# Ring of six places for each table and eight query-weight blocks kept per layer, in a one-core decoder kernel

### What is the reference?

```python
def peer_ffn(hn, w_q, subkeys, u, v):          # hn: 16 + 256 tokens of 1024
    q = (xt @ w_q).reshape(n, PEER_HEADS, 2, PEER_HALF)   # w_q: 1024 x 2048
    s = jnp.einsum('nhcd,ckd->nhck', q, subkeys)
    ...                                        # two top-16 lists, then top 16 of the 256 sums
        u_sel = u[ic]                          # 128 rows of 1024 for each token
        v_sel = v[ic]
        act = jax.nn.gelu(jnp.einsum('cd,ced->ce', xc, u_sel), approximate=False) * gc
        return jnp.einsum('ce,ced->cd', act, v_sel)

for layer in range(2):
    h = h + (dsa_attention if layer == 0 else stick_breaking_attention)(...)
    h = h + peer_ffn(rms_norm(h, ffn_norm[layer]), ...)
```

### What does the change do?

The ring is now six places for U rows (0 to 5) and six for V rows (8 to 13). Its places 6, 7, 14 and 15 hold query-weight blocks. Eight blocks of each layer's query weights, not four, are loaded once and stand for the second tile: in layer 0 six of them outside `weight_blocks`, in layer 1 seven. Four blocks fewer a layer are loaded. The step from which U rows use the extra places moves from 400 to 402, since it has to be a multiple of the ring's length. The two stretches in which the kept blocks' places are waited for stand before the first of them, which is now block 9 or 10 of the 16, not 13 or 14 (counted from 0, blocks 8 to 15 are kept).

```diff
--- before.py
+++ after.py
@@ -38,12 +38,12 @@
 TAKEN_BELOW = -3.2e38
 
 WB = 6
-RING = 8
+RING = 6
 LAG = 13
 
 TAIL = (9, 11, 13, 15)
 
-U_FROM, V_FROM = 400, 384
+U_FROM, V_FROM = 402, 384
 
 XC = META + P
 
@@ -202,7 +202,7 @@
         s_rope = sem("s_rope")
         s_win = [sem(f"s_win{c}") for c in range(8)]
         s_wb = [sem(f"s_wb{k}") for k in range(WB)]
-        s_kept = {(l, k): sem(f"s_kept{l}{k}") for l in range(2) for k in range(2 + l)}
+        s_kept = {(l, k): sem(f"s_kept{l}{k}") for l in range(2) for k in range(6 + l)}
         s_wbu = sem("s_wbu")
         s_wqu = sem("s_wqu")
         s_h0 = sem("s_h0")
@@ -318,12 +318,14 @@
 
 
         KEPT_IN, KEPT_FROM = {}, {}
-        for _l, _kept in ((0, (q_t[1][:, :], x2_t[:, 0:D])), (1, (hx[:, 0, :], XR[:, 0, :], q_t[1][:, :]))):
+        SPARE = tuple(ring[:, k, :] for k in (6, 7, 14, 15))
+        for _l, _kept in ((0, (q_t[1][:, :], x2_t[:, 0:D]) + SPARE), (1, (hx[:, 0, :], XR[:, 0, :], q_t[1][:, :]) + SPARE)):
             _first, _second = STEPS[_l, 1] + (8 if _l == 0 else 20), STEPS[_l, 2] + (8 if _l == 0 else 20)
-            for _k in range(4):
-                KEPT_FROM[_second + 12 + _k] = _first + 12 + _k
-                if _k < len(_kept):
-                    KEPT_IN[_first + 12 + _k] = _kept[_k], s_kept[_l, _k]
+            for _k in range(8):
+                KEPT_FROM[_second + 8 + _k] = _first + 8 + _k
+                if _k >= 8 - len(_kept):
+                    _j = _k - 8 + len(_kept)
+                    KEPT_IN[_first + 8 + _k] = _kept[_j], s_kept[_l, _j]
         BLOCKS, loads, slots = [], {}, [(-1, k) for k in range(WB)]
         for _b in range(len(STREAM)):
             if _b in KEPT_FROM:
@@ -439,7 +441,7 @@
             return place_of(r, 0, U_FROM, U_LATE, s_lu)
 
         def v_place(r):
-            return place_of(r, RING, V_FROM, V_LATE, s_lv)
+            return place_of(r, 8, V_FROM, V_LATE, s_lv)
 
         ENDS = {7: (0, 1), 8: (0, 0), 16: (0, 2), 24: (1, 1), 32: (1, 2)}
 
@@ -549,6 +551,7 @@
                     sp.wait_ge(s_pv, 2 * ATT[1, 1] + 2)
                     sp.wait_ge(s_xh, NORM["b", 0] + 1)
                     sp.wait_ge(s_dots, 16 * 9)
+                    sp.wait_ge(s_wbu, STEPS[0, 2] + 24)
 
             for b, (kind, m) in enumerate(STREAM):
                 if b in KEPT_FROM:
@@ -626,10 +629,7 @@
             def v_rows_of(n, k):
                 if n == 0 and k < RING:
 
-                    if k < RING - 1:
-                        pool.wait_ge(s_wqu, k + 1)
-                    else:
-                        pool.wait_ge(s_proj, PARTS[0, "q"])
+                    pool.wait_ge(s_wqu, k + 1)
                 r = 16 * n + k
                 if r == V_FROM:
```

### What did one profiled run look like?

The page is one execution under the profiler, slowest core; times in us unless marked ns, Lnnn a source line. Parts: engine busy times, 40 slices in busy tenths (PEclk is TensorE's granted clock), DMA queues, the critical chain, the costliest instruction groups (busy, mean ns, idle before and its releaser), DMA issues.

```text
span 1696.5 us, 14687 instructions
## 1 busy us (share of the span) xinstructions
PE 1403.0 (83%) x4334; PEld 684.0 (40%) x4334; DVE 1040.7 (61%) x2780; ACT 414.3 (24%) x979; POOL 1107.6 (65%) x1079
## 2 busy tenths in 40 slices
PE   7988979999874869898798599789898567778677
PEld 3445533366421235433464245344464232333233
DVE  4678586575566665685637675686656466655443
ACT  2233222222212122341213222342213121221111
POOL 1048758776766666777766666778777666666664
PEclk9999989999997889999999998889999788788788
DMA  8269989999998999999999999999999999999997
GB/s 304 68 232 380 409 300 334 407 387 406 409 408 346 352 373 409 409 362 410 409 407 409 410 382 410 409 348 376 409 409 409 368 384 378 360 358 365 371 365 285
DMA packets 177662, 624.67 MB, mean 368 GB/s; under 512 B 19320, under 2 KB 23200, under 8 KB 177584
## 3 DMA queue, kind: packets, MB, share of 16 engines
q0 software_dynamic: 152064, 553.72, 84.1%
q1 hardware_dynamic: 25520, 70.02, 10.9%
HBM read 622.62 MB, written 1.05 MB: 368 GB/s over the span
## 4 chain that ended last, share of the span: by engine, by line
PE 49%; issue 14%; POOL 11%; DMA 9%; DVE 8%; another core or an unknown queue 6%; ACT 2%; SPq 0%; POOLq 0%; DVEq 0%; ACTq 0%
PE banks L1684 35%; POOL arena L609 10%; DMA arena<-in_peer_v_dram,ids 6%; PE banks L1553 4%; DMA arena<-in_peer_u_dram,ids 3%; DVE arena L1304 2%; PE banks L1381 2%; PE banks L1516 2%; PE banks L1329 1%; PE banks L1490 1%; PE banks L1518 1%; PE banks L1610 1%; PE banks L1597 1%; DVE ndex_scores_and_softplus L1149 0%
## 5 line engine op out<-in xcount | busy, mean ns | idle before, releaser
L1684 PE MATMUL banks<-arena,diagonals 128*128 128x512 f32 (+1 forms) x1808 | 865.5, 620 | 132.5 <-issue 67.1
L609 POOL DMA_INDIRECT arena<-in_peer_u_dram,ids x472 | 498.2, 1056 | 254.2 <-issue 138.7
L609 POOL DMA_INDIRECT arena<-in_peer_v_dram,ids x456 | 484.4, 1062 | 258.1 <-issue 122.4
L1684 PEld LDWEIGHTS banks<-arena,diagonals 128*128 128x128 f32 (+1 forms) x1808 | 335.3, 195 | 582.0 <-issue 525.5
L1304 DVE SCALAR_TENSOR_TENSOR arena<-arena,x_rows 128x1024 f32<-128x1024 f32 x266 | 324.1, 1220 | 200.8 <-DMA arena<-in_peer_u_dram,ids 156.3
L1304 DVE SCALAR_TENSOR_TENSOR arena<-arena,banks 128x1024 f32<-128x1024 f32 x206 | 250.0, 1218 | 126.3 <-DMA arena<-in_peer_u_dram,ids 85.4
L903 ACT ACTIVATE diagonals<-ident,activations 128x128 f32<-128x128 f32 x512 | 158.0, 392 | 394.7 <-remote 152.4
L1553 PEld LDWEIGHTS banks<-x_norm_T,weight_blocks 128*128 128x128 f32 x800 | 100.1, 193 | 28.5 <-issue 28.4
L1553 PE MATMUL banks<-x_norm_T,weight_blocks 128*128 128x128 f32 (+1 forms) x800 | 101.8, 280 | 5.2 <-issue 5.2
L885 ACT ACTIVATE gelu<-dots 128x8 f32<-128x8 f32 x66 | 13.8, 209 | 292.5 <-DVE arena L1304 141.3
L1304 DVE SCALAR_TENSOR_TENSOR weight_blocks<-weight_blocks,banks 128x1024 f32<-128x1024 f32 x53 | 64.5, 1218 | 32.8 <-DMA weight_blocks<-in_peer_u_dram,ids 26.0
(11 more groups left out here) (278 smaller groups left out, 1264.4 us busy)
## 6 DMA issues: line engine op xcount, KB each, us to landing
weight_blocks<-in_peer_w_q_dram SPq DMA_DIRECT2D x51, 512.0 KB
weight_blocks<-in_a_w_o_dram SPq DMA_DIRECT2D x16, 512.0 KB
weight_blocks<-in_b_w_q_dram SPq DMA_DIRECT2D x16, 512.0 KB
weight_blocks<-in_b_w_o_dram SPq DMA_DIRECT2D x16, 512.0 KB
arena<-in_peer_u_dram,ids POOLq DMA_INDIRECT x472
arena<-in_peer_v_dram,ids POOLq DMA_INDIRECT x456
arena<-in_a_w_in_dram SPq DMA_DIRECT2D x6, 1024.0 KB, 14.2
weight_blocks<-in_kv_w_dram SPq DMA_DIRECT2D x8, 512.0 KB
```

The source lines that it names most:

```text
L609: pool.indirect_dma_start(out=place, out_offset=None, in_=table, in_offset=bass.IndirectOffsetOnAxis(ap=ids[:, k:k + 1], axis=0)).then_inc ...
L1684: ins = mm(bank[:w, 6 + m, :], DG[:, k, :w], place[:, 512 * m:512 * m + 512], start=first, stop=k == (14 if n == NG - 1 else 15) and n in ...
```

### What were the times without the change?

| | |
|---|---|
| time before, median of 3 runs | 1695.85 us (1695.34 to 1705.19) |
| the profiled execution's own time, and its span | 1698.34 us, span 1696.5 us |
| busy: TensorE matmul, weight load | 1403.0 us, 684.0 us |
| busy: VectorE, ScalarE, GpSimd | 1040.7 us, 414.3 us, 1107.6 us |
| read from memory, mean rate over the span | 622.62 MB, 368 GB/s |
| mean granted TensorE clock | 0.921 of full speed |

### Faster or slower?

The edit cost 1.0% of the run time.

The kernel now takes 1712.75 us, the median of 13 runs (1708.96 to 1723.22), where 13 runs of the kernel before on the same chip have a median of 1695.85 us. The ratio is 1.0102 with a 95% interval of 1.0075 to 1.0129: 17 us slower. The profiled execution has a span of 1709.8 us.

The account below looks back on a forecast made before the run. The prediction took memory traffic to bound the kernel through most of the span. From 1,696 us it took 10 for saved transfers and added 14 for shorter rings: 1,700 us, range 1,685 to 1,727.

Parts of the forecast that it names:

- 10 us saved on transfers: Second tile's query projections, each layer: eight 512 KB loads fewer, 4.2 MB, 10.3 us at 409 GB/s, entered as -10.
- 14 us lost by the shorter rings: U and V rings, four places fewer for rows in flight: loss estimated at 10 to 15 us, entered as +14.
- Full queues: Second tile's query projections: DMA queues are full at 409 GB/s, so 10.3 us of removed transfers, 5 us a layer, count.
- GpSimd's waits for TensorE, on the V side: V ring: 70 waits, 80.3 us, grow by a third to a half, 25 to 40 us; DMA engines lose a third.
- a store for bursts: Gather rings: two to three places in flight at 2.9 us a step; the store shrinks from about five steps to three.
- Nothing in the last 300 us: Last 300 us: extra places still give U 12 and V 14, so no loss is counted there.

### Why was the prediction right about the direction and wrong about the parts?

The prediction was 1,700 us, 4 us slower, in a range of 1,685 to 1,727, from two terms: 10 us saved on transfers, 14 us lost by the shorter rings. The kernel came out 17 us slower (1.0102), inside the range. That the forecast came as near as it did is partly luck: the saving of 10 us did not come, a cost of 8 us was not thought of, and the rings cost 9 us and not 14, so 1,696 + 9 + 8 = 1,713. The main cause of the outcome is that the change hinders the gathers, in two ways of about the same size, while its saved loads bring nothing in the end:

- **The shorter rings cost 9 us.** With only the rings shortened to six and six, and everything else as before, the ratio was 1.0053 (1.0024 to 1.0082), 4 to 14 us.
- **The bunched weight loads cost 8 us more.** The kept blocks go to places that are free early, so ten loads start together at 133 us, where before six did and the next four were spread over 25 us. With one more wait that lets no load run more than six ahead of the blocks in use, the changed kernel fell from 1.0102 to 1.0055 (1.003 to 1.008), the figure of the rings alone. The difference of 0.0047 has an interval of about 0.0037 to either side. The same cost shows without the pacing: the changed kernel with its eight loads put back took 1.0112, and differs from the shorter rings alone (1.0053) only in where the first tile's blocks go and when they can load. Since the pacing also spreads the six loads that started together before, how much of its gain is the four more loads is not settled.
- **The eight saved loads are worth nothing in the total.** Leaving them out with rings of eight gave 1.0025 (0.9995 to 1.0054), and putting them back into the changed kernel gave 1.0112 (1.008 to 1.0143) where that has 1.0102. Loading eight more than before gave 0.9969 (0.9936 to 1.0002), in a kernel where the first tile's loads were also less bunched.

Point by point:

- *Full queues, so 10.3 us less of transfers lies on the path: this step failed.* The rate of 409 GB/s in the second tile's query projections was read rightly, and in the traces the gathers do get ahead there, by 9.2 us in the two stretches together when eight loads are left out. The step from the stretch to the end was missing. A gain in one stage counts only if the stages behind it keep it; here none of the timed comparisons shows any of it left. The running of the weight stream ahead was also left out of the sum: I counted what the change removes, and not when the rest would now start, though the order of the weight queue and its waits were in the diff.
- *GpSimd's waits for TensorE, on the V side, grow by 25 to 40 us, and a third of that is lost: near in size, but the mechanism isn't borne out.* A third of 25 to 40 is 8 to 13 us, not the 10 to 15 written, and the sum took 14. With both rings at six these waits rose from 80.3 to 109.1 us and the time by 9 us, about such a third. But with only the V ring shortened they rose even to 119.6 us, and the time by 0.3% (0.9999 to 1.0059), while with only the U ring shortened the ratio was 1.0115 (1.0078 to 1.0151), and with four U places 1.033 in a single execution; GpSimd's waits for VectorE went from 16.8 to 64.9 and 160.1 us. I priced the larger wait; what taking a place away costs is another question. GpSimd issues both tables' gathers in one order, so a stop on the U side stops both; that this is why the U side is dearer was not tested.
- *A transfer takes 6 to 8 us from issue to use, so two to three of the places are in flight and the rest is a store for bursts.* The 6 to 8 us were read from the shorter transfers of the chain. The same chain of the kernel before also holds one of 12.35 us (`792.91 12.35 DMA arena<-in_peer_u_dram,ids`). And one burst was new. Where ten loads start at once, a U gather took 14.5 us to its use, where it took 12.4 us with the shorter rings alone and 9.6 us before; at 2.9 us a step that is five of the six places. On this the Trainium skill, in "DMA: Bandwidth & Descriptors" under "Issuing engines are not separate DMA queues", says that DMAs started by different engines run on the same 16 DMA engines and interleave. The traces agree: where the loads on the SyncE queue were spread, the gather on GpSimd's queue came back to 10.2 us.
- *Nothing in the last 300 us.* From the 384th pair of gathers to the last, the 528th, the change loses 1.4 us more, and the kernel with eight loads fewer and full rings 3.9 us. No loss there can be put to the rings.

Left open: where the transfers' gain is lost again, and why six and six places (1.0053) came out cheaper than six U and eight V places (1.0115). The difference of 0.0062 has an interval of about 0.0047 to either side, so it may be small. GpSimd's waits for VectorE were 27.1 us in the one and 64.9 us in the other; whether the time follows from this was not tested.

### What carries over to other kernels?

A place that a load no longer needs also takes away a brake: after any change of buffers, ask which transfers will now start early and what they will stand before, and pace a bulk stream that shares the DMA engines with short gathers. Price a buffer by taking places away, from each ring in turn and from both together (here the costs did not add), and not by the waits that are there now. And where a stretch runs at the ceiling of the memory rate, bytes saved there are a gain of that stretch only; whether it reaches the end needs a run of its own, in which nothing else moves: the one that added bytes also changed when the other loads started.

### What did the runs show that I had not expected?

The busy share of the DMA engines overstates the load. In the trace of the kernel after, from 110 to 1680 us, cut into 2 us pieces, the engines are busy 1.03 at 400 GB/s and more, where a packet of 4 KB takes 163 ns, and still 0.86 at 250 to 300 GB/s, where it takes 200 ns. Pieces at 400 GB/s and more number 567 of 785 before and 516 after. That count doesn't give the time either: with the eight loads left out and full rings it is 494, in a kernel at 1.0025.

The granted TensorE clock rose with the V ring's six places, without a faster kernel: on the mean of the timed runs it was 0.936 with six and six, 0.936 with eight U and six V places, 0.934 after the change, but 0.923 with six U and eight V places and 0.922 in the kernel before beside them. The one run with four U and eight V places, the slowest, had 0.937, so the number of V places is not the only thing that goes with it.
